# Relative position bias of a two-layer block: products with the table as stationary side, and rows repeated by DMAs

## The chip, the cores and the metric

The kernel runs on one core of one Trainium2 chip. The metric is the device time of one execution in microseconds (us); less is better. The engines of a core are TensorE (PE, matrix products; its weight loads are listed as PEld), VectorE (DVE), ScalarE (ACT), GpSimd (POOL) and SyncE (SP), which here issues every DMA.

## The reference

Two blocks run one behind the other over one sequence of 512 tokens, 1024 wide. The first is a hybrid layer (sparse attention and a recurrent mixer). The second has two layers with a feed-forward each; the first of these is called layer two here. It has a differential attention of six heads with a relative position bias, and a cross attention to 256 memory tokens. What is computed of the bias:

```python
def t5_bucket(rel):                     # 32 buckets by signed distance
    ...
def diff_attention(q, k, v, qk_norm_g, lam_vecs, out_norm_g, rel_bias, lam_init):
    ...
    lam = jnp.exp(jnp.sum(lv[0] * lv[1])) - jnp.exp(jnp.sum(lv[2] * lv[3])) + lam_init
    table = rel_bias.astype(jnp.float32)          # [32 buckets, 6 heads]
    def attend_block(args):
        qb, b_idx = args
        q_pos = b_idx * Q_BLOCK + jnp.arange(Q_BLOCK)
        logits = jnp.einsum('bhmqd,bhmkd->bhmqk', qb, k).astype(jnp.float32)
        bias = table[t5_bucket(key_pos[None, :] - q_pos[:, None])]
        logits = logits + jnp.transpose(bias, (2, 0, 1))[None, :, None]
        ...
```

The bias of a head depends on the distance between key and query alone, so 640 values of a head (a line) hold all that a block of 128 queries needs; query row p reads the line from another place.

## The kernel before

Every engine runs its own program, written out ahead of time. In layer two there are two streams of work: the dense one (projections, output products, feed-forward, in steps) and the side one (norms, bias, key norms, memory attention, differential attention, in steps). A hand-written list `plan` of ones and zeros says in which order each engine takes its next dense step (1) or its next side step (0); `weave` follows it on all five engines. The order on an engine never changes at run time: an instruction whose semaphore isn't there holds all that is behind it.

**The dense stream.** Weights come in tiles of 128x1024 (512 KB) through a ring: SP loads a tile into one of 3 raw buffers (`Ring.load`, L171), VectorE rounds it into one of 4 high slots (`Ring.round`, L180), GpSimd subtracts to give the low part (`Ring.rest`, L187), and PE multiplies (`product`, L206 to L208: three products for each pair of operands). In `Projection`, a job uses one or two tiles. At the first step of a job that starts with tile n, SP asks for loads up to tile n + 6 and VectorE for rounding up to tile n + 3; a load of tile n waits until tile n - 3 has been split (`s_lo`), rounding waits for the load and for the products of tile n - 4. A feature job of one tile has 4 dense steps, each six products of 128x512 on PE; the job of the values has two tiles and 8 steps of twelve products of 128x256. The tiles of `w_diff` are taken in the order mq (2 tiles), then for each head queries and keys, and behind the queries and keys of heads 0, 2 and 4 two tiles of values. When the bias begins, two steps of the first head's query tile have gone when the bias begins.

**The side stream** is, in order: `Opening` (13 steps), the norm `Gained` (10), `Bias` (9), `MemoryKeys` twice (2 each: squares on ScalarE, a sum on PE, logarithm and exponential on ScalarE, the product on VectorE), `MemoryAttention` (15: two for the query norms, then score steps), `DiffAttention`, a norm.

**The bias.** VectorE copies the 32x6 table into `spread`, each entry 128 times (L1707). For each head PE multiplies `spread` of that head (stationary, 32x128) with the one-hot matrix `bucket` (moving, 32x640) in two parts of 512 and 128 columns (L1696); since all columns of the stationary side are the same, all 128 rows of the result are the head's line. VectorE copies the result to one of two `row` buffers (L1718), SP writes it to scratch memory in HBM (`put`, L1671) as 128 rows of 640, and reads it back (`fetch`, L1677) with a row step of 639 instead of 640, so that row p of `strip` starts at another place of the line. Lambda is made by a small product (L1700) and an exponential (L1731). `DiffAttention.combine` (L2183) adds `strip` to the scores; its first unit waits until all six lines have been written.

Elsewhere, in the first layer, four DMAs copy 64 partitions to the other 64, 128 KB each (`l1a_other<-l1c_ct`, L654 and L655, issued from 229.66 to 231.51 us).

Of the kernel before, what the change touches and what calls it, by code (L numbers as in the profile page):

```python
# [26 lines left out]
P = 128  # L27
# [5 lines left out]
HD = 64  # L33
# [19 lines left out]
DH = 6  # L53
# [3 lines left out]
RB = 32  # L57
LAM_INIT = 0.8 - 0.6 * math.exp(0.0)
REL = 640
# [14 lines left out]
class Memory:  # L74
# [11 lines left out]
    def sems(self, *names):  # L86
        got = [self.nc.alloc_semaphore(f"{self.tag}_{n}") for n in names]
        self.stack.callback(SPENT.extend, got)
        return got
# [524 lines left out]
class Sparse:  # L614
# [12 lines left out]
    n = len(order)  # L627
# [889 lines left out]
class Opening:  # L1517
# [3 lines left out]
    n = 13  # L1521
# [119 lines left out]
class Bias:  # L1641
# [3 lines left out]

    n = DH + 3

    def __init__(self, nc, tag, k, shelf, strip, lam, banks, small, banks_free):
        self.nc, self.k, self.strip, self.lam = nc, k, strip, lam
        self.table, self.bucket = shelf.sb("table", [RB, DH]), shelf.sb("bucket", [RB, REL])  # L1650
        self.row, self.lv = shelf.sb("row", [P, 2, REL]), shelf.sb("lv", [1, 2, 2, HD])
        self.spread = shelf.sb("spread", [RB, DH, P])
        self.prod, self.dot = shelf.sb("prod", [1, 2, HD]), shelf.sb("dot", [1, 2])
        self.e = shelf.sb("e", [P, 2])
        self.line = nc.dram_tensor("bias_line", (DH, P, REL), F32, kind="Internal").ap()
        self.ps, self.pl, self.banks_free = banks, small, banks_free
        (self.i_t, self.i_b, self.i_l, self.s_b, self.s_row, l0, l1, self.s_d, self.s_pl, self.s_e, self.s_end,
         self.s_sp) = sems(nc, tag, "it", "ib", "il", "b", "row", "line0", "line1", "d", "pl", "e", "end", "spread")
        self.s_line = [l0, l1]
        self.s_strip = sems(nc, tag, *(f"strip{h}" for h in range(DH)))  # L1660
        self.parts = ((0, 512), (512, REL))
# [7 lines left out]
    def put(self, sp, h):  # L1669
        sp.wait_ge(self.s_row, 2 * h + 2)  # L1670
        sp.dma_start(self.line[h, :, :], self.row[:, h % 2, :]).then_inc(self.s_line[h % 2], 16)  # L1671

    def fetch(self, sp, h):

        sp.wait_ge(self.s_line[h % 2], 16 * (h // 2) + 16)
        src = bass.AP(tensor=self.line.tensor, offset=h * P * REL + P - 1, ap=[[REL - 1, P], [1, T]])
        sp.dma_start(self.strip[:, h % 3, :], src).then_inc(self.s_strip[h], 16)  # L1677

    def sync(self, sp):
        yield  # L1680
        for h in range(DH + 2):
            if h >= 1 and h - 1 < DH:
                self.put(sp, h - 1)
            if 3 <= h < 6:
                self.fetch(sp, h - 3)
            yield

    def tensor(self, pe):
        pe.wait_ge(self.i_b, 16)
        pe.wait_ge(self.s_sp, 1)  # L1690
        pe.wait_ge(*self.banks_free)
        for h in range(DH):
            for n, (a, b) in enumerate(self.parts):
                if h >= 1:
                    pe.wait_ge(self.s_row, 2 * h - 1 + n)
                self.nc.tensor.matmul(self.ps[n][:, 0:b - a], lhsT=self.spread[:, h, :], rhs=self.bucket[:, a:b],  # L1696
                                      start=True, stop=True).then_inc(self.s_b, 1)
            yield
        pe.wait_ge(self.s_d, 2)
        self.nc.tensor.matmul(self.pl, lhsT=self.k["ones"][0:1, :], rhs=self.dot[:, :],  # L1700
                              start=True, stop=True).then_inc(self.s_pl, 1)
        yield

    def vector(self, dve):
        nc, lv, lam = self.nc, self.lv, self.lam
        dve.wait_ge(self.i_t, 16)
        nc.vector.tensor_copy(self.spread[:, :, :], self.table[:, :].unsqueeze(2).broadcast_to([RB, DH, P])  # L1707
                              ).then_inc(self.s_sp, 1)
        dve.wait_ge(self.i_l, 16)
        nc.vector.tensor_tensor(self.prod[:, :, :], lv[:, :, 0, :], lv[:, :, 1, :], ALU.mult).then_inc(self.s_d, 1)  # L1710
        dve.wait_ge(self.s_d, 1)
        nc.vector.tensor_reduce(self.dot[:, :], self.prod[:, :, :], AX.X, ALU.add).then_inc(self.s_d, 1)
        for h in range(DH):
            for n, (a, b) in enumerate(self.parts):
                dve.wait_ge(self.s_b, 2 * h + n + 1)
                if h >= 2:
                    dve.wait_ge(self.s_line[h % 2], 16 * (h // 2))
                nc.vector.tensor_copy(self.row[:, h % 2, a:b], self.ps[n][:, 0:b - a]).then_inc(self.s_row, 1)  # L1718
            yield
        yield  # L1720
# [6 lines left out]
    def scalar(self, act):  # L1727
        for h in range(DH):
            yield
        act.wait_ge(self.s_pl, 1)  # L1730
        self.nc.scalar.activation(self.e[:, :], self.pl, ACT.Exp).then_inc(self.s_e, 1)  # L1731
        yield
# [212 lines left out]
class DiffAttention:  # L1945
# [221 lines left out]
    def combine(self, dve, n):  # L2167
        nc, N = self.nc, len(self.units)
        if n < N:
            h, t = self.units[n]  # L2170
            w = self.width(t)
            if n == 0:
                for i in range(2):
                    dve.wait_ge(self.bias.s_line[i], 16 * (DH // 2))
            if t == 0:
# [727 lines left out]
def second_layer(u, kt1, vt1):  # L2903
# [76 lines left out]
    plan += [1] * 9 + [0] + [1] * 3 + [0]  # L2980
    plan += spread(4, 13) + spread(18, 15) + [0, 1, 0, 1, 0]
    plan += spread(10, 6) + spread(14, 6) + spread(10, 7) + spread(14, 7) + spread(12, 22) + [1] * 2
# [442 lines left out]
```

## Time and profile before

| | |
|---|---|
| Time, median of 3 runs | 1934.56 us (1932.63 to 1938.84) |
| The profiled execution's own time | 1933.61 us |
| Its span | 1931.8 us |
| Mean granted clock of TensorE | 0.966 |
| Busy: PE, VectorE, ScalarE, GpSimd | 93%, 49%, 28%, 36% of the span |
| DMA, mean over the span | 74 GB/s |

The span goes from the first to the last instruction of the core; the time holds what lies around it too. The granted clock is a share of full speed. The times in the rows below are microseconds from the start of the span.

### The profile page before, as it was taken

The page shows a single profiled execution, that of the slowest core. Times are in us where ns is not written, and L with a number is a line of the kernel's source. Part 1 is how long each engine was busy: PE and PEld are TensorE (multiplying, and loading weights), DVE is VectorE, ACT ScalarE, POOL GpSimd, SP SyncE. Part 2 cuts the span into 40 slices and gives each one's busy share as a digit, 9 for nine tenths or more (in the row PEclk, how much of TensorE's full clock was granted, in tenths as well). Part 3 has the DMA queues.
Part 4 walks back from the last instruction along what each step waited for, and adds up shares of the span by engine and source line. Part 5 has one row for each costly group of instructions (what it writes and reads, how often), then busy time and mean ns, then how long its engine had stood idle before and what let it go on. Part 6 is the DMA issues. An engine that isn't in the chain of part 4 may idle for free.

```text
span 1931.8 us, 28399 instructions
## 1 busy us (share of the span) xinstructions
PE 1803.0 (93%) x11800; PEld 1444.1 (75%) x11800; DVE 955.4 (49%) x1645; ACT 542.9 (28%) x1090; POOL 704.1 (36%) x333
## 2 busy tenths in 40 slices
PE   8999888889788988986999999999999899999999
PEld 5688667777676676764888888887777588888887
DVE  6675256566644434555566654123345266555411
ACT  3111112344423154545322221003422332222100
POOL 4333100000243311321655555454323275555542
PEclk9999999998898899998999999998999899999999
DMA  5222210000131411210322233331112133332222
GB/s 175 66 87 94 65 45 3 3 2 2 35 122 63 136 36 58 68 53 22 97 93 97 97 99 98 98 99 60 55 57 67 41 100 98 99 97 95 94 96 77
DMA packets 43205, 142.48 MB, mean 74 GB/s; under 512 B 5267, under 2 KB 7077, under 8 KB 42950
## 3 DMA queue, kind: packets, MB, share of 16 engines
q1 hardware_dynamic: 43078, 140.67, 22.3%
q8 instruction: 94, 1.54, 0.3%
q14 instruction: 33, 0.27, 0.0%
HBM read 136.06 MB, written 4.06 MB: 73 GB/s over the span
## 4 chain that ended last, share of the span: by engine, by line
PE 50%; DVE 2%; ACT 2%; issue 1%; POOL 1%; DMA 0%; DVEq 0%; SPq 0%; ACTq 0%
PE b_p_bank L206 16%; PE b_p_bank L208 15%; PE b_p_bank L207 15%; PE b_p_bank L2559 0%; PE b_p_bank L2554 0%; POOL b_wlo L187 0%; PE b_p_bank L2541 0%; DVE l_sc L2183 0%; PE b_p_bank L1890 0%; DVE l_mx L2189 0%; PE b_p_bank L1866 0%; PE b_p_bank L2498 0%; PE b_p_bank L2497 0%; DVE l3t_ke L2672 0%; DMA gate_w<-in_gate_w 0%
## 5 line engine op out<-in xcount | busy, mean ns | idle before, releaser
L187 POOL TENSOR_TENSOR b_wlo<-b_raw,b_whi 128x1024 fp32r<-128x1024 f32 x238 | 582.6, 2451 | 830.7 <-DVE b_whi L180 830.7
L206 PE MATMUL b_p_bank<-b_hi,b_whi 128*128 128x512 f32 x1008 | 407.4, 404 | 7.6 <-PEq L71 6.6
L180 DVE CAST b_whi<-b_raw 128x1024 fp32r<-128x1024 f32 x238 | 182.2, 773 | 457.6 <-PE b_p_bank L208 388.0
L208 PE MATMUL b_p_bank<-b_hi,b_wlo 128*128 128x512 f32 x1008 | 397.1, 394 | 0.0
L207 PE MATMUL b_p_bank<-b_lo,b_whi 128*128 128x512 f32 x1008 | 397.1, 394 | 0.0
L206 PEld LDWEIGHTS b_p_bank<-b_hi,b_whi 128*128 128x128 f32 x1008 | 192.0, 191 | 52.9 <-issue 13.4
L207 PEld LDWEIGHTS b_p_bank<-b_lo,b_whi 128*128 128x128 f32 x1008 | 192.1, 191 | 40.8 <-issue 2.6
L208 PEld LDWEIGHTS b_p_bank<-b_hi,b_wlo 128*128 128x128 f32 x1008 | 191.9, 190 | 41.0
L206 PE MATMUL b_p_bank<-f_mhi,b_whi 128*128 128x512 f32 x352 | 136.9, 389 | 0.0
L207 PE MATMUL b_p_bank<-f_mlo,b_whi 128*128 128x512 f32 x352 | 136.9, 389 | 0.0
L208 PE MATMUL b_p_bank<-f_mhi,b_wlo 128*128 128x512 f32 x352 | 136.9, 389 | 0.0
L206 PE MATMUL l_p_bank<-b_hi,b_whi 128*128 128x512 f32 x240 | 100.2, 417 | 0.2 <-POOL b_wlo L187 0.2
L512 ACT ACTIVATE f_cv<-b_p_bank,b_taps 128x512 f32<-128x512 f32 x88 | 63.8, 776 | 110.1 <-DVE b_p_bank L460 110.1
L207 PE MATMUL l_p_bank<-b_lo,b_whi 128*128 128x512 f32 x240 | 93.8, 391 | 0.0
L208 PE MATMUL l_p_bank<-b_hi,b_wlo 128*128 128x512 f32 x240 | 93.7, 390 | 0.0
L689 POOL TENSOR_TENSOR b_lo<-l1c_ct,b_hi 128x512 fp32r<-128x512 f32 x4 | 5.0, 1272 | 211.5 <-ACT b_hi L858 211.3
L518 ACT ACTIVATE f_sg<-f_cv 128x512 f32<-128x512 f32 x44 | 27.9, 634 | 191.7 <-DVE f_cv L470 191.7
L536 POOL TENSOR_TENSOR f_mlo<-f_m,f_mhi 128x512 fp32r<-128x512 f32 x44 | 56.7, 1289 | 57.0 <-ACT f_mhi L521 57.0
L206 PEld LDWEIGHTS b_p_bank<-f_mhi,b_whi 128*128 128x128 f32 x352 | 66.1, 188 | 13.8
L207 PEld LDWEIGHTS b_p_bank<-f_mlo,b_whi 128*128 128x128 f32 x352 | 66.1, 188 | 13.8
L208 PEld LDWEIGHTS b_p_bank<-f_mhi,b_wlo 128*128 128x128 f32 x352 | 66.1, 188 | 13.6
L465 DVE SCALAR_TENSOR_TENSOR f_cv<-b_p_bank,b_taps,f_cv 128x511 f32<-128x511 f32 x88 | 62.5, 750 | 13.6 <-ACT f_cv L512 13.6
(428 smaller groups left out, 3106.4 us busy)
## 6 DMA issues: line engine op xcount, KB each, us to landing
b_raw<-in_w_up SPq DMA_DIRECT2D x88, 512.0 KB, 3.6
b_raw<-in_w_down SPq DMA_DIRECT2D x44, 512.0 KB, 3.6
b_raw<-in_w_in SPq DMA_DIRECT2D x32, 512.0 KB, 3.6
b_raw<-in_w_out SPq DMA_DIRECT2D x24, 512.0 KB, 3.6
b_raw<-in_w_gla SPq DMA_DIRECT2D x22, 512.0 KB, 3.7
b_raw<-in_w_diff SPq DMA_DIRECT2D x20, 512.0 KB, 3.7
b_raw<-in_w_mem SPq DMA_DIRECT2D x8, 512.0 KB, 3.7
all_x<-in_x SPq DMA_DIRECT2D x8, 256.0 KB, 6.0
```

The source lines that it names most:

```text
L180: self.nc.vector.tensor_copy(self.hi[:, n % SLOTS, :], self.raw[:, n % RAWS, :]).then_inc(self.s_hi, 1)
L187: self.nc.gpsimd.tensor_tensor(self.lo[:, n % SLOTS, :], self.raw[:, n % RAWS, :], self.hi[:, n % SLOTS, :].bitcast(F32), ALU.subtract).th ...
L206: nc.tensor.matmul(acc, lhsT=left[0], rhs=right[0], start=first, stop=False)
L207: nc.tensor.matmul(acc, lhsT=left[0], rhs=right[1], start=False, stop=False)
L208: return nc.tensor.matmul(acc, lhsT=left[1], rhs=right[0], start=False, stop=last)
L465: nc.vector.scalar_tensor_tensor(out=self.cv[:, b, 1:T], in0=acc[b][:, 0:T - 1], scalar=tap(4 * b + 1), in1=self.cv[:, b, 1:T], op0=ALU.mu ...
L512: nc.scalar.activation(self.cv[:, b, :], acc[b][:, :], ACT.Identity, scale=self.taps[:, j, 4 * b + 2:4 * b + 3], bias=self.taps[:, j, 4 * ...
L518: nc.scalar.activation(self.sg[:, :], self.cv[:, 1, :], ACT.Silu).then_inc(self.s_sg, 1)
L536: self.nc.gpsimd.tensor_tensor(self.m_lo[:, j - 1, :], self.m[:, :], self.m_hi[:, j - 1, :].bitcast(F32), ALU.subtract).then_inc(self.s_ml, 1)
L689: nc.gpsimd.tensor_tensor(self.lo[:, n, :], m.ct[:, CT_GN + n, :], self.hi[:, n, :].bitcast(F32), ALU.subtract).then_inc(self.s_mlo, 1)
```

## The change

The table itself becomes the stationary side: two products (512 and 128 columns) give all six lines at once, head h in partition h of the result. Two copies bring them to a `row` buffer of 6x640. Six DMAs follow, one for each head; each reads the head's line from its one partition 128 times (a source with a step of zero) and writes the same 128 rows of 640 to scratch memory as before. The copy into `spread` goes. Each line has a semaphore of its own. The bias has 4 side steps now instead of 9: products, then copies with lambda's product and the six `put`, then lambda, then three `fetch`. The plan around it is written anew: before, four dense steps lay among the thirteen side steps of bias and key norms and eighteen among the fifteen of the memory attention; now it is nine among eight, and thirteen among fifteen.

```diff
--- before.py
+++ after.py
@@ -1643,20 +1643,19 @@
 
 
 
-    n = DH + 3
+    n = 4
 
     def __init__(self, nc, tag, k, shelf, strip, lam, banks, small, banks_free):
         self.nc, self.k, self.strip, self.lam = nc, k, strip, lam
         self.table, self.bucket = shelf.sb("table", [RB, DH]), shelf.sb("bucket", [RB, REL])
-        self.row, self.lv = shelf.sb("row", [P, 2, REL]), shelf.sb("lv", [1, 2, 2, HD])
-        self.spread = shelf.sb("spread", [RB, DH, P])
+        self.row, self.lv = shelf.sb("row", [DH, REL]), shelf.sb("lv", [1, 2, 2, HD])
         self.prod, self.dot = shelf.sb("prod", [1, 2, HD]), shelf.sb("dot", [1, 2])
         self.e = shelf.sb("e", [P, 2])
         self.line = nc.dram_tensor("bias_line", (DH, P, REL), F32, kind="Internal").ap()
         self.ps, self.pl, self.banks_free = banks, small, banks_free
-        (self.i_t, self.i_b, self.i_l, self.s_b, self.s_row, l0, l1, self.s_d, self.s_pl, self.s_e, self.s_end,
-         self.s_sp) = sems(nc, tag, "it", "ib", "il", "b", "row", "line0", "line1", "d", "pl", "e", "end", "spread")
-        self.s_line = [l0, l1]
+        (self.i_t, self.i_b, self.i_l, self.s_b, self.s_row, self.s_d, self.s_pl, self.s_e, self.s_end) = sems(
+            nc, tag, "it", "ib", "il", "b", "row", "d", "pl", "e", "end")
+        self.s_line = sems(nc, tag, *(f"line{h}" for h in range(DH)))
         self.s_strip = sems(nc, tag, *(f"strip{h}" for h in range(DH)))
         self.parts = ((0, 512), (512, REL))
 
@@ -1667,35 +1666,34 @@
         sp.dma_start(self.lv[:, :, :, :].rearrange("p a b d -> p (a b d)"), k["lam"]).then_inc(self.i_l, 16)
 
     def put(self, sp, h):
-        sp.wait_ge(self.s_row, 2 * h + 2)
-        sp.dma_start(self.line[h, :, :], self.row[:, h % 2, :]).then_inc(self.s_line[h % 2], 16)
+        src = self.row[h:h + 1, :].unsqueeze(1).broadcast_to([1, P, REL])
+        sp.dma_start(self.line[h:h + 1, :, :], src).then_inc(self.s_line[h], 16)
 
     def fetch(self, sp, h):
 
-        sp.wait_ge(self.s_line[h % 2], 16 * (h // 2) + 16)
+        sp.wait_ge(self.s_line[h], 16)
         src = bass.AP(tensor=self.line.tensor, offset=h * P * REL + P - 1, ap=[[REL - 1, P], [1, T]])
         sp.dma_start(self.strip[:, h % 3, :], src).then_inc(self.s_strip[h], 16)
 
     def sync(self, sp):
         yield
-        for h in range(DH + 2):
-            if h >= 1 and h - 1 < DH:
-                self.put(sp, h - 1)
-            if 3 <= h < 6:
-                self.fetch(sp, h - 3)
-            yield
+        sp.wait_ge(self.s_row, 2)
+        for h in range(DH):
+            self.put(sp, h)
+        yield
+        yield
+        for h in range(3):
+            self.fetch(sp, h)
+        yield
 
     def tensor(self, pe):
+        pe.wait_ge(self.i_t, 16)
         pe.wait_ge(self.i_b, 16)
-        pe.wait_ge(self.s_sp, 1)
         pe.wait_ge(*self.banks_free)
-        for h in range(DH):
-            for n, (a, b) in enumerate(self.parts):
-                if h >= 1:
-                    pe.wait_ge(self.s_row, 2 * h - 1 + n)
-                self.nc.tensor.matmul(self.ps[n][:, 0:b - a], lhsT=self.spread[:, h, :], rhs=self.bucket[:, a:b],
-                                      start=True, stop=True).then_inc(self.s_b, 1)
-            yield
+        for n, (a, b) in enumerate(self.parts):
+            self.nc.tensor.matmul(self.ps[n][0:DH, 0:b - a], lhsT=self.table[:, :], rhs=self.bucket[:, a:b],
+                                  start=True, stop=True).then_inc(self.s_b, 1)
+        yield
         pe.wait_ge(self.s_d, 2)
         self.nc.tensor.matmul(self.pl, lhsT=self.k["ones"][0:1, :], rhs=self.dot[:, :],
                               start=True, stop=True).then_inc(self.s_pl, 1)
@@ -1703,20 +1701,14 @@
 
     def vector(self, dve):
         nc, lv, lam = self.nc, self.lv, self.lam
-        dve.wait_ge(self.i_t, 16)
-        nc.vector.tensor_copy(self.spread[:, :, :], self.table[:, :].unsqueeze(2).broadcast_to([RB, DH, P])
-                              ).then_inc(self.s_sp, 1)
         dve.wait_ge(self.i_l, 16)
         nc.vector.tensor_tensor(self.prod[:, :, :], lv[:, :, 0, :], lv[:, :, 1, :], ALU.mult).then_inc(self.s_d, 1)
         dve.wait_ge(self.s_d, 1)
         nc.vector.tensor_reduce(self.dot[:, :], self.prod[:, :, :], AX.X, ALU.add).then_inc(self.s_d, 1)
-        for h in range(DH):
-            for n, (a, b) in enumerate(self.parts):
-                dve.wait_ge(self.s_b, 2 * h + n + 1)
-                if h >= 2:
-                    dve.wait_ge(self.s_line[h % 2], 16 * (h // 2))
-                nc.vector.tensor_copy(self.row[:, h % 2, a:b], self.ps[n][:, 0:b - a]).then_inc(self.s_row, 1)
-            yield
+        yield
+        for n, (a, b) in enumerate(self.parts):
+            dve.wait_ge(self.s_b, n + 1)
+            nc.vector.tensor_copy(self.row[:, a:b], self.ps[n][0:DH, 0:b - a]).then_inc(self.s_row, 1)
         yield
         dve.wait_ge(self.s_e, 1)
         nc.vector.tensor_tensor(lam[:, :], self.e[:, 1:2], self.e[:, 0:1], ALU.subtract).then_inc(self.s_end, 1)
@@ -1725,8 +1717,7 @@
         yield
 
     def scalar(self, act):
-        for h in range(DH):
-            yield
+        yield
         act.wait_ge(self.s_pl, 1)
         self.nc.scalar.activation(self.e[:, :], self.pl, ACT.Exp).then_inc(self.s_e, 1)
         yield
@@ -2170,8 +2161,8 @@
             h, t = self.units[n]
             w = self.width(t)
             if n == 0:
-                for i in range(2):
-                    dve.wait_ge(self.bias.s_line[i], 16 * (DH // 2))
+                for i in range(DH):
+                    dve.wait_ge(self.bias.s_line[i], 16)
             if t == 0:
                 dve.wait_ge(self.bias.s_strip[h], 16)
                 nc.vector.memset(self.strip[0:64, h % 3, T - 64:T], NEG).then_inc(self.s_g, 1)
@@ -2978,7 +2969,7 @@
     plan = [0] + [1] * 16 + [1] * 6 + spread(10, 7)
     plan += [1, 0] * 4 + [0] + spread(26, 8)
     plan += [1] * 9 + [0] + [1] * 3 + [0]
-    plan += spread(4, 13) + spread(18, 15) + [0, 1, 0, 1, 0]
+    plan += [0, 1, 0, 1, 0, 1] + spread(6, 5) + spread(13, 15) + [0, 1, 0, 1, 0]
     plan += spread(10, 6) + spread(14, 6) + spread(10, 7) + spread(14, 7) + spread(12, 22) + [1] * 2
     plan += [1] * 5 + spread(8, 4) + [1] * 3
     plan += [1, 0] * 4 + [1] * 4 + [0] + [1] * 2 + [0]
```

## Rows read from the trace of the kernel before

**Rows 1.** The page's chain that ended last, share of the span by engine.

```profile
PE 50%; DVE 2%; ACT 2%; issue 1%; POOL 1%; DMA 0%; DVEq 0%; SPq 0%; ACTq 0%
```

**Rows 2.** Windows by stage: length, busy (xinstructions) by engine, granted clock, DMA share, GB/s.

```profile
651.80:669.70 17.90, 14.65 (x33) 7.71 (x33) 7.78 (x14) 0.00 (x0) 2.18 (x1) 0.62 0.51 169
...
669.70:684.00 14.30, 10.07 (x27) 7.07 (x27) 3.00 (x8) 9.10 (x11) 2.37 (x1) 0.76 0.27 90
```

**Rows 3.** Timeline of PE at the bias: start, us, engine, line, out<-in, count.

```profile
641.90 0.39 PE L208 MATMUL b_p_bank<-b_hi,b_wlo 128*128 128x512 f32 x1
...
642.13 0.39 PE L206 MATMUL b_p_bank<-b_hi,b_whi 128*128 128x512 f32 x1
...
651.88 1.31 PE L1696 MATMUL b_p_bank<-bi_bucket,bi_spread 32*128 32x512 f32 x4 [0.45 <-DVE bi_spread L1707]
...
663.21 0.80 PE L206 MATMUL b_p_bank<-b_hi,b_whi 128*128 128x512 f32 x1
...
665.51 0.63 PE L208 MATMUL b_p_bank<-b_hi,b_wlo 128*128 128x512 f32 x1
...
669.49 0.28 PE L1700 MATMUL b_p_bank<-bi_dot,all_ones 1*128 1x2 f32 x2
```

**Rows 4.** Timeline of VectorE at the bias: table copy, first row copies.

```profile
649.65 2.13 DVE L1707 COPY bi_spread<-bi_table 32x768 f32<-32x768 f32 x1
...
654.36 0.86 DVE L1718 COPY bi_row<-b_p_bank 128x512 f32<-128x512 f32 x2
```

**Rows 5.** Timeline of PE and VectorE: key sum, memory attention, diff attention.

```profile
674.14 1.02 PE L1767 MATMUL b_p_bank<-l_sqb,all_heads 128*128 128x512 f32 x2
...
685.27 1.95 PE L1853 MATMUL b_p_bank<-all_heads,l_sqb 128*128 128x2 f32 x16 [0.43 <-ACT l_sqb L1813]
...
689.77 1.12 PE L1866 MATMUL b_p_bank<-l_kt,l_mq 64*128 64x256 f32 x4
...
693.26 0.70 PE L1866 MATMUL b_p_bank<-l_kt,l_mq 64*128 64x256 f32 x4 [0.74 <-ACT pr_x L1829]
...
703.96 0.70 PE L1866 MATMUL b_p_bank<-l_kt,l_mq 64*128 64x256 f32 x4
...
706.19 0.29 DVE L1925 TENSOR_TENSOR om_om<-b_p_bank,l_rsm 128x128 f32<-128x128 f32 x1 [0.46 <-PE b_p_bank L1890]
...
707.49 0.70 PE L1866 MATMUL b_p_bank<-l_kt,l_mq 64*128 64x256 f32 x4
...
717.00 1.29 DVE L180 CAST b_whi<-b_raw 128x1024 fp32r<-128x1024 f32 x2
...
740.53 0.49 PE L2103 MATMUL b_p_bank<-l_qk 64*128 64x128 f32 x4 [3.79 <-DVE l_qk L2139]
```

**Rows 6.** Timeline of SP's DMA issues: the weight loads around the bias.

```profile
620.76 33.57 SPq L171 DMA_DIRECT2D b_raw<-in_w_diff  x9
...
675.50 74.56 SPq L171 DMA_DIRECT2D b_raw<-in_w_diff  x7
```

**Rows 7.** DMA issues: out<-in, count, KB each, median us to landing.

```profile
all_x<-in_x SPq DMA_DIRECT2D x8, 256.0 KB, 6.0
...
b_raw<-in_w_diff SPq DMA_DIRECT2D x20, 512.0 KB, 3.7
...
bias_line<-bi_row SPq DMA_DIRECT2D x6, 320.0 KB, 2.3
...
l_strip<-bias_line SPq DMA_DIRECT2D x6, 256.0 KB, 3.3
...
bi_table<-in_table SPq DMA_DIRECT2D x1, 0.8 KB, 1.6
```

**Rows 8.** Windows of 1 us with heavy DMA (columns as in rows 2).

```profile
231.00:232.00 1.00, 0.74 (x2) 0.49 (x3) 0.00 (x0) 0.99 (x2) 0.00 (x0) 1.00 0.90 215
...
671.00:672.00 1.00, 1.00 (x3) 0.75 (x3) 0.00 (x0) 0.80 (x1) 0.00 (x0) 0.50 0.85 335
```

**Rows 9.** The page's DMA queue of the program: packets, MB, share.

```profile
q1 hardware_dynamic: 43078, 140.67, 22.3%
```

## Prediction

> **What bounds the kernel now.** I read the page's chain first: of the chain of work that ended last TensorE (PE) holds half, far ahead of any other engine, and DMA 0% [rows 1]. So a change pays only if it takes time out of PE's order or fills a place where PE waits. Next I cut the stretch around the change into stages [rows 2]. From 651.8 to 669.7 us, where the bias is made, PE works at a mean granted clock of 0.62 of full speed (of its two levels, 1.2 and 2.4 GHz, mostly the lower); from 669.7 to 684 us it is busy 10.07 of 14.3 us, so 4.2 us are waits. The reader should see two kinds of loss there: slow work and waiting. Then the timeline, engine by engine [rows 3 to 6], and last the DMAs [rows 7 to 9].
>
> I call "piece" one step of the dense program: six products of 128x512, 0.23 us apart at full clock [rows 3], so 1.4 us. The tiles of w_diff are d0, d1 (mq), d2, d3 (head 0), d4, d5 (values), d6, d7 (head 1), d8, d9 (head 2). Two pieces of d2 lie ahead of the bias.
>
> **What is removed.** PE issues twelve products in `Bias.tensor`, each two in the trace; the after version issues two. They fill 651.9 to 663.2 us (11.3 us) and, behind one piece that ends at 666.1 (665.51 and its 0.63), the time to 669.8 us with the small product of lambda (3.7 us): 15.0 us [rows 3]. The first head's two took 1.3 us of that (1.31 us is four records, two products); two stay, and lambda's 0.3 us stays. A 6-column stationary side is not in the trace; I price it like the 128-column one, and even at nothing it would be 1.3 us less. Gain 13.4 us.
>
> Clock: during the bias the granted clock is at the lower level, and the six products of the piece behind it start 0.46 us apart in the mean (663.21 to 665.51, five steps) instead of 0.23 [rows 3]. That piece and about as many behind lambda's product, thirteen in all, lose 0.2 us each: 2.6 us. With two bias products between dense pieces I expect the upper level to hold. Gain 2.6 us.
>
> VectorE loses a 2.13 us copy (L1707) and ten of twelve row copies, 0.86 us for two [rows 4]; none is on the path once PE no longer waits for them. I cost them at nothing: dense pieces cover them. The two copies left keep their length along the free axis, so 0.86 us.
>
> **What the new plan moves.** Between the bias and the memory attention there were four pieces for thirteen side steps; now there are nine for eight. The five more fill the waits of the two key norms, whose chain ScalarE-PE-ScalarE-VectorE makes PE wait. Worked through: bias products 651.7 to 653.0; six side steps with five pieces and lambda to 660.5, where the first key sum starts. From there the chain needs the same 11.1 us to the query sums (674.14 to 685.27), so 671.6, then some 1.5 for these and 1.4 for a piece: first score of the memory attention at 674.5, against 689.77 [rows 5], 15.3 us sooner. The stretch from there to the first score of the diff attention (740.53) was 50.8 us; it loses four pieces (5.7 us) and gains one place without a piece, where PE waits 0.7 us for ScalarE (as at 693.26): 45.8, ending at 720.3. In all 20.2 us sooner. Checked by parts: 13.4 + 2.6 + 4.2 of filled waits = 20.2. The steps of the memory attention are 3.53 us (703.96 to 707.49), and PE is full in them, so a piece moved out is time out.
>
> **What is added.** Six DMAs (`put`) are issued back to back once both row copies are done, at about 656 us. Each writes the same 320 KB as before, but reads them 128 times from one partition's 2560 bytes, where the old one read 128 partitions. No row of before has such a source. Bounds: the old put landed in 2.3 us [rows 7], so six need at most 14 us if the source does not matter. Against that low end speak rows 8: from 231 to 232 us the first layer's copies between halves (64 partitions to 64, L654) keep the DMA engines busy for 0.90 of the time and move 215 GB/s, 239 per full share; from 671 to 672 us the old put of head 5, from 128 partitions, moves 335 at 0.85, 394 per full share. Engines that are busy but slower stand in line at the partitions: that is my reading, which these rows bear out but don't prove. At the far end, one partition serves at the pace of one of the sixteen engines: 394/16 = 24.6 GB/s gives 13.3 us for 327,680 bytes, 80 us for six; by the whole run, whose DMAs all go through one queue, q1 (140.67 MB in 22.3% of sixteen engines' span, 20.4 GB/s each [rows 9]) 96 us. The old put's own data time, its 2.3 us less the 1.6 of the tiny table [rows 7], is 0.7 us on sixteen engines, so 11.2 us on one and 67 us for six. The 64-partition copies say that the source counts, so I take the far side, and the middle of 67 and 80: 73 us.
>
> The Trainium skill, page "SBUF — State Buffer", section "Door 1: The DMA port swizzle", says that a DMA's rate goes with how many of sixteen ports its partitions reach, about 27.2 GB/s each, and that partitions 0 to 3 share one; rows 8 agree in direction for 64 partitions. By that the six take an estimated 72 us and the sum below would be 1954 us.
>
> **Who waits for the puts.** SP issues all DMAs, in the order of its program, into that one queue, and eight 256 KB loads issued together took 6.0 us each where a lone one of that size took 3.3 [rows 7]: they stand behind each other. Behind the puts comes the load of d9, issued when d6 is split (about 660 us), then the three `fetch`, which hold SP until lines 0 to 2 have landed, then the loads of d10 and on. Up to d8 all were loaded by 654.3 us [rows 6]: that is the cover. In before d9 was issued at 675.5 [rows 6] and cast at 717 [rows 5], over 35 us of slack. In after, the cast of d9 is the fifteenth piece from the bias, behind the fifth score step of the memory attention. That step's scores come at 674.5 + 14.2 (689.77 to 703.96) less one piece, 687.3; VectorE's part of it ends 2.5 us later, the cast of d8 takes 0.7: VectorE stands at d9 from about 690.5 us. d9 lands at 656 + 73 + 3.7 [rows 7] = 732.7. VectorE is in order: the next score maxima wait behind the cast, ScalarE's exponentials for them, and PE, after one more piece and one score step, for those. The stall is 42.2 us. When it ends the strips and d10 land within some 5 us and are needed later, so nothing else is late. The clock falls in the stall (cost up to 2.6 us), while PE is a piece ahead (1.4): I take 0.
>
> **Sum.** The profiled execution took 1933.6 us, its span 1931.8, the rest lies around it; the median of three is 1934.6. 1933.6 - 20.2 + 42.2 = 1955.6 us, 1955 rounded. The price decides: if d9 lands by 690.5, so six puts in 31 us, nothing is lost; the break-even is at 51 us.
>
> **Rivals.**
> *The source does not matter.* 14 us or less for six: all landed by 672, the full gain stays, 1933.6 - 20.2 = 1913 us. For it: each packet is 2560 bytes as before, and the destination is the same. Against it: rows 8. Chance 0.24.
> *The puts are slow, but d9 does not stand behind them*, because engines done with their shares take the load. Then the next late thing is the first diff-attention step, which needs all six lines: 656 + 73 + 2.3, and strip 0 with 3.3: 734.6 against 720.3. Stall 14, 1928 us. Against it: the 6.0 us of loads in line. Chance 0.06.
> *The puts take some 48 to 55 us*, by two partitions being read side by side: about no change, 1930 to 1940. Chance 0.06.
> *The puts take longer still*, 96 us by the run's mean or more: 1933.6 - 20.2 + 65 = 1978 and up. Chance 0.08.
> The forecast, 58 to 90 us for six, 1940 to 1973: chance 0.56.
>
> **Numbers.** A change under 0.3% (6 us) can't be told from none here. Faster: 0.24 + 0.06 = 0.30. Same: the fourth case and the low edge of the forecast, 0.06. Slower: the rest, 0.64. The range reaches from the fast rival to above the forecast's middle: 1911 to 1968 leaves out the tail of both, some 0.18. The forecast's own range is 1940 to 1973.
>
> **What would show it.** Right: the puts land 10 us or more apart and the last over 60 us after issue; VectorE's cast of d9 idles some 40 us for a DMA; the first memory score comes near 674.5 us; the clock holds 1.0 from 652 to 690. Wrong: puts landing in 2 to 4 us each, and the diff attention starting near 720 us. If the time is 1955 but the wait sits at the strips, the step on the order of the queue was wrong.

## The result and the profile after

The changed kernel takes 1956.94 us (median of 4 runs, 1955.44 to 1958.96), the kernel before, run beside it, 1934.32 us (4 runs). The ratio is 1.0114, with a 95% interval of 1.0094 to 1.0134: slower by 22.6 us, against a forecast of 1955. The profiled execution took 1956.12 us, its span is 1954.3 us. (Two executions among the experiments below, of 3502 and 7182 us, are left out of their ratios.)

PE's timeline of the changed kernel, at the points of [rows 3] and [rows 5]: bias, the piece behind it, lambda, the next piece, the two key sums, the query sums, three scores of the memory attention and the first score of the diff attention.

```profile
656.97 1.23 PE L1694 MATMUL b_p_bank<-bi_bucket,bi_table 32*6 32x512 f32 x4 [0.35 <-ACT b_col L259]
658.13 0.63 PE L206 MATMUL b_p_bank<-b_hi,b_whi 128*128 128x512 f32 x1
...
660.82 0.58 PE L1698 MATMUL b_p_bank<-bi_dot,all_ones 1*128 1x2 f32 x2
661.33 0.68 PE L206 MATMUL b_p_bank<-b_hi,b_whi 128*128 128x512 f32 x1
...
667.09 1.02 PE L1758 MATMUL b_p_bank<-l_sqb,all_heads 128*128 128x512 f32 x2
...
672.34 1.13 PE L1758 MATMUL b_p_bank<-l_sqb,all_heads 128*128 128x512 f32 x2 [1.41 <-ACT l_sqb L1746]
...
678.22 3.07 PE L1844 MATMUL b_p_bank<-all_heads,l_sqb 128*128 128x2 f32 x16 [1.89 <-ACT l_sqb L1804]
...
683.99 1.23 PE L1857 MATMUL b_p_bank<-l_kt,l_mq 64*128 64x256 f32 x4
...
687.57 0.70 PE L1857 MATMUL b_p_bank<-l_kt,l_mq 64*128 64x256 f32 x4 [0.53 <-ACT pr_x L1820]
...
736.99 1.22 PE L1857 MATMUL b_p_bank<-l_kt,l_mq 64*128 64x256 f32 x4 [34.26 <-ACT pr_x L1820]
...
766.94 0.49 PE L2094 MATMUL b_p_bank<-l_qk 64*128 64x128 f32 x4 [3.79 <-DVE l_qk L2130]
```

Read it as two distances. From the bias to the memory attention's first score it is now 27.0 us (37.9 before): a gain of 10.9. From there to the diff attention it is 83.0 us (50.8 before), and the row at 736.99 holds 34.3 of them in one wait. PE names ScalarE as the releaser, which itself was waiting; the waits of the stretch lead on (first fence), and VectorE's timeline shows the end of it (second):

```profile
ACT pr_x L1820 <- DVE l_nbm L1907: 50.6, 8, 35.2
...
PE b_p_bank L1857 <- ACT pr_x L1820: 35.7, 4, 34.3
DVE b_whi L180 <- DMA b_raw<-in_w_diff: 32.3, 1, 32.3
```

```profile
699.54 0.68 DVE L180 CAST b_whi<-b_raw 128x1024 fp32r<-128x1024 f32 x1
...
732.57 0.69 DVE L180 CAST b_whi<-b_raw 128x1024 fp32r<-128x1024 f32 x1 [32.35 <-DMA b_raw<-in_w_diff]
```

The columns of the first fence are who waited for whom, microseconds in all, times, and the longest. PE waits for ScalarE, ScalarE for VectorE's score maxima, VectorE for the load of d9. What held that load is in SP's timeline, the answer to [rows 6]:

```profile
659.31 48.07 SPq L1670 DMA_DIRECT2D bias_line<-bi_row  x6
707.42 10.51 SPq L171 DMA_DIRECT2D b_raw<-in_w_diff  x1
717.98 12.62 SPq L1676 DMA_DIRECT2D l_strip<-bias_line  x3
```

The six puts alone keep SP for 48 us, since an issue now takes 10.8 us in the median and 13.0 at most; d9, behind them in SP's program, is issued only at 707.42. A put lands 37.2 us after its issue in the median (2.3 before [rows 7]). The windows, with the columns of [rows 2], show the DMA engines and the clock:

```profile
657.00:666.00 9.00, 9.00 (x32) 6.27 (x33) 3.08 (x8) 1.98 (x3) 3.87 (x2) 0.81 0.82 134
666.00:675.00 9.00, 7.59 (x43) 5.96 (x42) 1.35 (x2) 5.90 (x7) 2.81 (x2) 1.00 0.92 27
675.00:685.00 10.00, 8.11 (x44) 7.17 (x42) 1.35 (x2) 5.34 (x7) 0.00 (x0) 0.69 0.94 28
...
708.00:716.00 8.00, 0.00 (x0) 0.00 (x0) 0.00 (x0) 0.00 (x0) 0.00 (x0) 0.50 0.93 35
```

With one source partition, 0.92 of sixteen engines are busy and move 27 GB/s, 1.8 each; the old put moved 335 GB/s at 0.85 [rows 8]. The last row is the stall: nothing works, and the granted clock is at its lower level.

### The profile page after: what moved, and what is told of

Its sections match the earlier page's. It is cut to its first block, busy times and chain, and to the rows that moved or that the text cites. A ratio compares the mean times of both kernels' runs of the same rounds, so it can differ in the third digit from the quotient of the medians.

```text
span 1954.3 us, 28342 instructions
## 1 busy us (share of the span) xinstructions
PE 1797.2 (92%) x11780; PEld 1442.7 (74%) x11780; DVE 950.0 (49%) x1634; ACT 541.9 (28%) x1090; POOL 703.8 (36%) x333
## 4 chain that ended last, share of the span: by engine, by line
PE 49%; DVE 2%; ACT 1%; issue 1%; POOL 1%; DMA 0%; DVEq 0%; SPq 0%; ACTq 0%
PE b_p_bank L206 15%; PE b_p_bank L208 15%; PE b_p_bank L207 15%; PE b_p_bank L2550 0%; POOL b_wlo L187 0%; PE b_p_bank L2545 0%; DVE l_sc L2174 0%; PE b_p_bank L2532 0%; PE b_p_bank L1881 0%; DVE l_mx L2180 0%; PE b_p_bank L2488 0%; PE b_p_bank L1857 0%; PE b_p_bank L2489 0%; DVE l3t_ke L2663 0%; ACT L2601 0%
## 5 line engine op out<-in xcount | busy, mean ns | idle before, releaser
L206 PEld LDWEIGHTS b_p_bank<-b_hi,b_whi 128*128 128x128 f32 x1008 | 191.6, 190 | 54.3 <-issue 13.3
```

What stands on the lines that cost most here:

```text
L206: nc.tensor.matmul(acc, lhsT=left[0], rhs=right[0], start=first, stop=False)
```

## The experiments

All are told with two distances of their profiled execution as well: D, from the first bias product to the first score of the diff attention, which holds all that the change touches (88.65 us before, 109.97 after), and the wait of VectorE for a weight load in it.

**e1_sixteen** gives each put sixteen source partitions. `row` has 126 partitions (21 copies of the six lines, six apart), made by the same two products.

```diff
+        nc.vector.tensor_copy(self.stack[:, :, :], self.table[:, :].unsqueeze(1).broadcast_to([RB, 21, DH])
+                              ).then_inc(self.s_stack, 1)
...
-            self.nc.tensor.matmul(self.ps[n][0:DH, 0:b - a], lhsT=self.table[:, :], rhs=self.bucket[:, a:b],
+            self.nc.tensor.matmul(self.ps[n][0:126, 0:b - a], lhsT=self.stack[:, :, :], rhs=self.bucket[:, a:b],
...
-        src = self.row[h:h + 1, :].unsqueeze(1).broadcast_to([1, P, REL])
+        src = self.row[h:16 * DH:DH, :].unsqueeze(1).broadcast_to([16, 8, REL])
...
```

> The table's six columns stand 21 times side by side in the stationary side (one small copy by VectorE more), so each line lies on 21 partitions, six apart; each put reads 16 of them and writes 8 rows from each. Theory (a single source partition is the slow place): the puts land in 2 to 4 us each, all six within some 15 us, VectorE's cast of d9 waits for no DMA, and the time is 1914 us (the 20.2 us of the prediction) to 1919 us (20.2 less the 4.4 us by which the first memory score came later, counted from the bias, than I had it). Rival (the puts are slow for another reason, the step of zero in the source or their being issued back to back): still 10 us and more each, 1950 to 1957 us.

Ratio 0.9929 (0.9905 to 0.9953), median 1922.79 us, before 1936.19. A put lands in 5.2 us in the median, SP issues all six in 6.34 us, VectorE waits for no load, D is 76.24. A window of its DMAs, and PE's rows from the bias to the first memory score:

```profile
660.00:662.00 2.00, 2.00 (x10) 1.65 (x9) 0.87 (x4) 1.71 (x2) 0.00 (x0) 1.00 1.00 339
```

```profile
654.98 1.55 PE L1695 MATMUL b_p_bank<-bi_bucket,bi_stack 32*126 32x512 f32 x4 [0.35 <-ACT b_col L259]
...
665.23 1.02 PE L1762 MATMUL b_p_bank<-l_sqb,all_heads 128*128 128x512 f32 x2
...
670.49 1.12 PE L1762 MATMUL b_p_bank<-l_sqb,all_heads 128*128 128x512 f32 x2 [1.41 <-ACT l_sqb L1750]
...
676.37 3.57 PE L1848 MATMUL b_p_bank<-all_heads,l_sqb 128*128 128x2 f32 x16 [1.89 <-ACT l_sqb L1808]
...
682.63 0.97 PE L1861 MATMUL b_p_bank<-l_kt,l_mq 64*128 64x256 f32 x4
```

The source still has a step of zero (each partition is read eight times) and the puts are still back to back, so neither makes them slow by itself: the single source partition does. But the gain is 12.4 us in D, not the 20.2 of the prediction, and the time lies above the 1914 to 1919 us expected; a put, too, takes a little longer than the 2 to 4 us expected.

**e2_old_plan** puts the plan of before around e1_sixteen.

```diff
-    plan += [0, 1, 0, 1, 0, 1] + spread(6, 5) + spread(13, 15) + [0, 1, 0, 1, 0]
+    plan += spread(4, 8) + spread(18, 15) + [0, 1, 0, 1, 0]
```

> As e1_sixteen, but with the plan of before around it: four dense steps among the eight side steps of bias and key norms and eighteen among the fifteen of the memory attention, in place of nine and thirteen. Theory (the prediction's split): the products removed and the clock are worth 16.0 us and stay, the filled waits of 4.2 us go, so 4 us slower than e1_sixteen. Rival one: the waits are filled later anyway, within 1 us of e1_sixteen. Rival two: without pieces between them the short bias and the key norms leave PE waiting for more than before, 8 us or more slower than e1_sixteen.

Ratio 0.9921 (0.9899 to 0.9943), median 1919.3 us: by the ratios the same time as e1_sixteen, as rival one had it, and not 4 us more. But D, 73.13, is 3.1 us shorter in this execution than in that of e1_sixteen with the new plan, which nothing foresaw. PE's rows at the same points:

```profile
653.13 1.58 PE L1695 MATMUL b_p_bank<-bi_bucket,bi_stack 32*126 32x512 f32 x4 [0.35 <-ACT b_col L259]
...
660.15 1.38 PE L1762 MATMUL b_p_bank<-l_sqb,all_heads 128*128 128x512 f32 x2
...
665.75 1.13 PE L1762 MATMUL b_p_bank<-l_sqb,all_heads 128*128 128x512 f32 x2 [2.83 <-ACT l_sqb L1750]
...
671.63 1.95 PE L1848 MATMUL b_p_bank<-all_heads,l_sqb 128*128 128x2 f32 x16 [1.99 <-ACT l_sqb L1808]
...
675.40 1.23 PE L1861 MATMUL b_p_bank<-l_kt,l_mq 64*128 64x256 f32 x4
```

From the first key sum to the query sums it takes 11.5 us here and 11.1 in e1_sixteen, however many pieces lie between: ScalarE's chain sets that (four pieces there, three here). Ahead of the first key sum, where PE waits for nothing, e1_sixteen has three pieces more and takes 10.25 us against 7.02; from its query sums to the first score it takes 6.26 us against 3.77, at a granted clock of 0.67 from 673 to 683 us. Those two differences are 5.7 us; the 0.3 us between the sums and the score steps, which with fewer pieces in them take 2.3 us less, leave 3.1.

The 2.5 us behind the query sums are not the new plan's alone. e4_six_places below has the same plan, its clock is at the upper level there, and it takes 3.41 us (673.92 to 677.33). The windows of e1_sixteen (first) and e4_six_places (second):

```profile
673.00:683.00 10.00, 8.11 (x43) 7.68 (x43) 1.35 (x2) 5.48 (x7) 0.00 (x0) 0.67 0.16 54
```

```profile
670.00:680.00 10.00, 7.77 (x61) 6.90 (x60) 2.27 (x5) 6.89 (x10) 0.33 (x1) 1.00 0.78 55
```

**e3_four_near** gives each put four source partitions, neighbours: each line stands on 16 partitions in a row, of which four are read.

```diff
...
-        src = self.row[h:h + 1, :].unsqueeze(1).broadcast_to([1, P, REL])
+        src = self.row[16 * h:16 * h + 4, :].unsqueeze(1).broadcast_to([4, P // 4, REL])
...
```

> Each line lies on 16 partitions in a row; each put reads four neighbours of them (16h to 16h+3) and writes 32 rows from each. Theory one (four neighbours share one way out, as the page of the Trainium skill that the prediction named says): six puts take some 69 us as with one partition, 1955 to 1958 us. Theory two (each partition has its own limit): a quarter, some 17 us for six, no wait at d9, 1914 to 1920 us.

Ratio 1.0015 (0.9997 to 1.0032), median 1938.01 us: between the two. D is 92.14, the wait at d9 16.34 us. A window of it, and VectorE's row:

```profile
665.00:675.00 10.00, 8.53 (x50) 6.77 (x48) 1.47 (x3) 7.12 (x8) 2.43 (x2) 1.00 0.24 29
...
685.00:695.00 10.00, 9.06 (x72) 7.53 (x71) 3.59 (x13) 4.59 (x14) 0.00 (x0) 1.00 0.24 69
```

```profile
712.99 0.69 DVE L180 CAST b_whi<-b_raw 128x1024 fp32r<-128x1024 f32 x1 [16.34 <-DMA b_raw<-in_w_diff]
```

Four neighbours give no more than one partition did, 29 GB/s, as theory one says. But only 0.24 of the engines serve such puts, and later the rate more than doubles at the same share: that fits puts of different lines, 16 partitions apart, that overlap. Theory one did not foresee it.

**e4_six_places** reads one partition for each put, but six far apart.

```diff
...
-        src = self.row[h:h + 1, :].unsqueeze(1).broadcast_to([1, P, REL])
+        src = self.row[19 * h:19 * h + 1, :].unsqueeze(1).broadcast_to([1, P, REL])
...
```

> Each put again reads one partition 128 times, but the six puts read partitions 0, 19, 38, 57, 76 and 95 in place of 0 to 5. Theory (the queue works the puts off one behind the other, so only one place is read at a time): some 69 us for six, 1955 to 1958 us. Rival (the puts overlap, and were slow because all six lay on neighbours): 12 to 25 us for six, 1914 to 1922 us.

Ratio 0.9975 (0.9957 to 0.9993), median 1928.38 us, again between: D is 83.18, the wait at d9 9.05. Two windows of it:

```profile
657.00:663.00 6.00, 6.00 (x27) 4.97 (x28) 1.61 (x4) 1.98 (x3) 2.39 (x1) 1.00 0.97 42
...
690.00:697.00 7.00, 5.54 (x38) 4.20 (x38) 1.89 (x6) 1.69 (x5) 2.36 (x1) 1.00 0.75 76
```

The rate rises from 42 to 76 GB/s: the puts overlap in part. A likely reading is that an engine done with its share of one put goes on to the next, at another place; that was only argued. The six took an estimated 43.5 us (first issue at 654.85, d9 cast at 702.08, less 3.7 for its own load). That is a little under the 48 to 55 us of the prediction's third rival.

**e5_four_far** is e3_four_near with the four partitions four apart.

```diff
-        src = self.row[16 * h:16 * h + 4, :].unsqueeze(1).broadcast_to([4, P // 4, REL])
+        src = self.row[16 * h:16 * h + 16:4, :].unsqueeze(1).broadcast_to([4, P // 4, REL])
```

> As e3_four_near (each put reads four partitions and writes 32 rows from each), but the four are 16h, 16h+4, 16h+8 and 16h+12 in place of four neighbours. In e3_four_near a packet of 2560 bytes went at a quarter of the DMA engines' share (0.20 to 0.27 from 660 us on) and 25 GB/s. Theory (neighbours share one way out, and the few engines that serve such a put stood in line at it): now each of the four goes at an engine's own pace, six puts in 20 to 25 us, no wait at d9, 1917 to 1923 us. Rival (a put with four source rows is served by a quarter of the engines, and that alone made it slow): as e3_four_near, d9 waits some 16 us, 1935 to 1940 us.

Ratio 0.9927 (0.9903 to 0.9952), median 1920.09 us, D is 76.14, and d9 is not waited for. A window of it:

```profile
657.00:662.00 5.00, 5.00 (x24) 4.13 (x23) 1.45 (x3) 1.58 (x2) 2.40 (x1) 1.00 0.25 93
```

The same share of the engines, 0.25, moves 93 GB/s instead of 29. So not the number of engines but the place of the four partitions made e3_four_near slow: neighbours share one way out. The Trainium skill, page "SBUF — State Buffer", section "Door 1: The DMA port swizzle", says so and gives 27.2 GB/s for a port; the traces agree, with 27 GB/s from one partition (the changed kernel) and 29 from four neighbours (e3_four_near).

**e6_one_way** is e4_six_places with six partitions in two groups, 32 apart.

```diff
+        at = (0, 1, 32, 3, 34, 35)[h]
+        src = self.row[at:at + 1, :].unsqueeze(1).broadcast_to([1, P, REL])
```

> As e4_six_places (one source partition for each put), but the six partitions are 0, 1, 32, 3, 34 and 35, which by the Trainium skill's page SBUF - State Buffer all share one way out. Theory (that table holds here): the puts can't overlap, some 70 us for six, d9 waits 30 to 36 us, 1953 to 1960 us. Rival (32 partitions further on is another way out): they overlap in part as in e4_six_places, d9 waits 5 to 16 us, 1926 to 1939 us.

Ratio 1.0129 (1.0091 to 1.0168), median 1958.05 us, D is 113.08. A window of it, and VectorE's row:

```profile
687.00:697.00 10.00, 9.72 (x73) 7.85 (x71) 3.35 (x13) 5.07 (x15) 1.74 (x1) 1.00 0.92 29
```

```profile
730.08 0.69 DVE L180 CAST b_whi<-b_raw 128x1024 fp32r<-128x1024 f32 x1 [34.90 <-DMA b_raw<-in_w_diff]
```

No overlap, 27 to 29 GB/s to the end. Distance alone does not help. By the Trainium skill's table in the section "Door 1: The DMA port swizzle" of the page "SBUF — State Buffer", partitions 0 to 3 and 32 to 35 share a port; the six of them read here behave so.

**e7_d9_first** is the changed kernel with the puts behind the load of d9 in SP's program.

```diff
     def sync(self, sp):
         yield
-        sp.wait_ge(self.s_row, 2)
-        for h in range(DH):
-            self.put(sp, h)
         yield
         yield
+        sp.wait_ge(self.s_row, 2)
+        for h in range(DH):
+            self.put(sp, h)
         for h in range(3):
```

> The changed kernel with one thing moved: the six puts are issued two side steps later, right ahead of the three fetches, so that the load of d9 lies ahead of them in SP's program. The puts stay as slow. Theory (the queue is worked off in order, and VectorE stands at whatever load lies behind the puts): no wait at d9; the wait moves to the next tile, d10, whose load lies behind the puts: VectorE comes to it 18 us later than to d9, the puts end some 3 us later, so some 20 to 28 us of wait there; 1942 to 1952 us. Rival one (the load of d10 comes through, only the first step of the diff attention waits for the lines): 1926 to 1936 us. Rival two (the order of the queue is of no account, d9 waits as before): 1953 to 1960 us.

Ratio 1.0073 (1.0048 to 1.0098), median 1951.86 us, D 101.97. SP's and VectorE's rows:

```profile
626.01 40.85 SPq L171 DMA_DIRECT2D b_raw<-in_w_diff  x10
666.91 48.05 SPq L1670 DMA_DIRECT2D bias_line<-bi_row  x6
```

```profile
699.88 1.29 DVE L180 CAST b_whi<-b_raw 128x1024 fp32r<-128x1024 f32 x2
743.71 0.69 DVE L180 CAST b_whi<-b_raw 128x1024 fp32r<-128x1024 f32 x1 [22.74 <-DMA b_raw<-in_w_diff]
```

d8 and d9 are cast together without a wait, and d10, now first behind the puts, is 22.74 us late, inside the 20 to 28 expected. VectorE stands at whatever load lies behind the puts.

**e8_pool_queue** is the changed kernel with the puts issued by GpSimd, through a queue of its own.

```diff
     def gpsimd(self, pool):
+        yield
+        pool.wait_ge(self.s_row, 2)
+        for h in range(DH):
+            self.put(pool, h)
...
-        sp.dma_start(self.line[h:h + 1, :, :], src).then_inc(self.s_line[h], 16)
+        self.nc.gpsimd.dma_start(self.line[h:h + 1, :, :], src).then_inc(self.s_line[h], 16)
```

> The changed kernel with the six puts issued by GpSimd instead of SP, so that they go through another queue than the loads of the weights. The puts stay as slow. Theory (d9 waited for its place in the queue, not for the engines): d9 lands in time or a few us late, the next late thing are the lines and strips, 1918 to 1936 us. Rival one (the DMA engines themselves are held by the slow packets, whichever queue they come from): d9 still waits 20 us and more, 1945 to 1960 us. Rival two (GpSimd's own program is held while the queue is full, as SP's was for 48 us): PE waits for a low part of the weights that GpSimd makes, 1945 us and more, with the wait at b_wlo.

Ratio 1.0099 (1.0062 to 1.0136), median 1953.88 us, D 109.29. GpSimd's, SP's and VectorE's rows:

```profile
649.87 3.25 POOL L1670 DMA_DIRECT2D bias_line<-bi_row  x6 [0.30 <-DVE bi_row L1708]
```

```profile
616.62 40.84 SPq L171 DMA_DIRECT2D b_raw<-in_w_diff  x10
```

```profile
722.23 0.69 DVE L180 CAST b_whi<-b_raw 128x1024 fp32r<-128x1024 f32 x1 [31.07 <-DMA b_raw<-in_w_diff]
```

GpSimd is held for 3.25 us only, so rival two falls. SP is free and has issued d9 by 657.5 us, yet it lands 65.1 us later. That is about as long as the slowest put took (69.4 us). Rival one holds: a place in another queue did not help while the engines were busy with the slow packets. Why an engine does not take d9's packets between the others is open.

**e9_between** takes e1_sixteen and lays the pieces where PE waited.

```diff
-    plan += [0, 1, 0, 1, 0, 1] + spread(6, 5) + spread(13, 15) + [0, 1, 0, 1, 0]
+    plan += [0, 0, 1, 0, 0, 0, 0, 1, 1, 1, 0, 0, 1, 1] + spread(16, 15) + [0, 1, 0, 1, 0]
```

> As e1_sixteen (fast puts), with the pieces laid where PE waited: one piece behind lambda's product, none between there and the first key sum, three between the first and the second key sum, three behind the second before the query sums, sixteen among the rest; in e1_sixteen it was five ahead of the first key sum, in e2_old_plan two, and both waited 1.4 to 2.8 us for the second sum and 1.9 to 2.0 us for the query sums. Theory (the five pieces of the changed plan lay ahead of the first key sum, where PE waited for nothing): these waits go, so 3 to 4 us less than e2_old_plan from the bias to the first score of the diff attention, and 1913 to 1917 us. Rival (ScalarE's chain sets the distance of the sums and the first sum comes no sooner, or the score steps wait instead): as e2_old_plan within 1.5 us.

**e10_old_plan_again** ran beside it, and **e11_between_again** is the same kernel as e9_between, on another chip; its profile is the one read below.

> The kernel of e2_old_plan once more, on the chip of e9_between, to compare the two there: 1917 to 1921 us.

> The kernel of e9_between once more, for a profile of an ordinary execution (the one profiled there took 7182 us, at a TensorE that was slow throughout). 1911 to 1918 us; from the first bias product to the first score of the diff attention 69 to 70 us in the theory of e9_between, 72 us and more in its rival.

e9_between: ratio 0.9894 (0.9876 to 0.9912), median 1915.0 us; e10_old_plan_again on the same chip: 0.9930 (0.9914 to 0.9946), 1921.59 us; e11_between_again: 0.9883 (0.9859 to 0.9908), 1914.12 us. Of all kernels here this one is the fastest, some 20 us ahead of the kernel before. D is 68.76 in e11_between_again, just under the 69 to 70 us expected, and 71.22 in e10_old_plan_again. PE's rows of e11_between_again:

```profile
652.29 1.41 PE L1695 MATMUL b_p_bank<-bi_bucket,bi_stack 32*126 32x512 f32 x4 [0.35 <-ACT b_col L259]
...
656.58 1.13 PE L1762 MATMUL b_p_bank<-l_sqb,all_heads 128*128 128x512 f32 x2
...
661.95 1.12 PE L1762 MATMUL b_p_bank<-l_sqb,all_heads 128*128 128x512 f32 x2
...
667.84 1.95 PE L1848 MATMUL b_p_bank<-all_heads,l_sqb 128*128 128x2 f32 x16 [0.58 <-ACT l_sqb L1808]
...
671.82 1.23 PE L1861 MATMUL b_p_bank<-l_kt,l_mq 64*128 64x256 f32 x4
```

The distance from the first key sum to the query sums is as before (11.26 us), but it holds six pieces and 0.58 us of waiting; the first key sum comes 4.29 us behind the bias. As the theory says, pieces there are free, and those ahead of the first sum were not. The two times beside each other differ by 6.6 us in the medians, D by only 2.5 us; where the rest lies is not shown.

| Profiled execution | first bias product | VectorE's wait for a load | D |
|---|---|---|---|
| before | 651.88 | none | 88.65 |
| after | 656.97 | d9, 32.35 | 109.97 |
| e1_sixteen / e5_four_far | 654.98 / 651.93 | none | 76.24 / 76.14 |
| e4_six_places | 652.51 | d9, 9.05 | 83.18 |
| e3_four_near | 655.46 | d9, 16.34 | 92.14 |
| e7_d9_first | 657.03 | d10, 22.74 | 101.97 |
| e8_pool_queue | 647.63 | d9, 31.07 | 109.29 |
| e6_one_way | 651.69 | d9, 34.90 | 113.08 |

The kernels with the new plan lie near one line: D is 76.2 plus the wait, within some 3 us. (e3_four_near and e4_six_places lie below it, the two whose clock held behind the query sums.) (The first bias product, behind the same code everywhere, starts between 647.6 and 657.0 us: that much two executions differ by themselves.)

## Why the prediction was right, and where not

**The puts: right, and their price nearly.** 73 us from 656 us was taken, d9's landing worked out as 732.7. They start at 659.31, and d9 is cast at 732.57: less its own 3.7 us that is an estimated 69.6 us, nearer to the term of 67 us (one engine's pace for all the data). That the two moments agree within 0.2 us is luck: a later start and a lower price cancel. That the source counts, read off [rows 8], is shown by e1_sixteen, e3_four_near and e5_four_far; what "standing in line at the partitions" means is finer than the prediction had it: the line forms at a group of partitions.

**The wait behind them: right in place, short in size, and the sum held in part by luck.** VectorE stood at d9, as forecast, and e7_d9_first shows that the order decides which load is late. But d9's load did not stand in the queue from 660 us on: SP was held by the puts and issued it only at 707.42. (Issued early, through another queue than the puts, it came as late: e8_pool_queue.) The wait was 32.35 us, not 42.2: VectorE came to d9 at 700.22 instead of 690.5. 5.3 us of that is the later start of the bias in this execution, and 4.2 the later first memory score, counted from the bias. Yet the sum held, because the load's landing sets the end of the stretch. What is gained or lost ahead of it goes into the wait, not into the time. Two more errors cancel: counted from the bias, the puts begin 2.0 us sooner than forecast and cost 3.4 us less, and from the cast of d9 to the diff attention it takes 34.4 us instead of 29.8. So D is 109.97 where the forecast has 110.8 (651.7 to 720.3 + 42.2).

The break-even, too, held roughly. At a price of 50.1 us (e3_four_near, 659.21 to 712.99 less 3.7) there was no change clear of noise, where the prediction had 51. At 43.5 (e4_six_places) its formula gives 7.5 us less than before; 7.8 were measured by the medians, 4.8 by the ratio.

**The products removed: right.** With lambda's product they took 15.0 us before, and take 1.7 now (656.97 to 658.13 and 660.82 to 661.33): 13.3 us less, where 13.4 were forecast. Together with the 2.6 us of clock, 16.0 were forecast; with the plan of before, D falls by 15.5 us (e2_old_plan) and 17.4 (e10_old_plan_again). That sum agrees, but the clock's part is not shown by itself: in e2_old_plan the granted clock was 0.62 from 653 to 662 us, as low as before.

**The clock: wrong in its course.** It was to hold 1.0 from 652 to 690 us. The windows show 0.81 behind the bias and 0.69 from 675 to 685. The piece behind the bias takes 2.7 us (658.13 to 660.82) instead of 1.4, and the query sums take 3.07 us where [rows 5] have 1.95.

**The gain ahead of the stall: the step that failed.** Without the stall it is 12.4 us (e1_sixteen), not 20.2. From the bias the prediction has 8.8 us to the first key sum, 11.1 to the query sums, 2.9 to the first score and 45.8 to the diff attention; e1_sixteen takes 10.25, 11.14, 6.26 and 48.59. The chain between the sums was worked out rightly. The first and the third stretch, 4.8 us too long, are the clock: the piece behind the bias, and the query sums with the piece behind them. The latter take 5.8 to 6.3 us in six executions with the new plan, but 3.4 in e3_four_near and e4_six_places with the same plan; what decides it is open.

The last stretch, 2.8 us too long, falls with the sentence "PE is full in them, so a piece moved out is time out". Four pieces (5.7 us) went out of the score steps, and the stretch became only 2.2 us shorter, since PE waits there for ScalarE 1.8 us more than before (before first, e1_sixteen second) and the granted clock, 1.00 from 700 us on before, is 0.83 from 703 to 713 us, behind the longest of these waits:

```profile
PE b_p_bank L1866 <- ACT pr_x L1829: 1.5, 2, 0.7
```

```profile
PE b_p_bank L1861 <- ACT pr_x L1824: 3.3, 4, 1.6
```

And the waits of the key norms, whose filling was priced at 4.2 us, became only 1.4 us shorter. Before, PE waited 4.23 us for the second key sum (the row below) and 0.43 for the query sums [rows 5]; in e1_sixteen it waits 1.41 and 1.89. Of the pieces now ahead of the query sums, five lie ahead of the first key sum (three before), where PE waits for nothing.

```profile
679.39 1.12 PE L1767 MATMUL b_p_bank<-l_sqb,all_heads 128*128 128x512 f32 x2 [4.23 <-ACT l_sqb L1755]
```

So the new plan gains nothing: by the ratios e1_sixteen and e2_old_plan take the same time, and D is 3 to 5 us longer (76.24 against 73.13 and 71.22), of which 2.5 and 2.9 us lie behind the query sums, where the clock differs. The stall hid this.

**The rivals.** "The source does not matter" falls with e1_sixteen. "d9 does not stand behind the puts" falls: e8_pool_queue takes it out of their queue and it still comes 31 us late. That source rows are read side by side is real where the rows lie at different places (e4_six_places), and hardly at 0 to 5: the six take 69.6 us there, an estimated 72.4 in e6_one_way, and the rate rises to 35 GB/s from 708 us on, where e6_one_way stays at 27. That fits partitions 4 and 5 having another way out than 0 to 3; it was not tested by itself. One sign was badly chosen: the last put was to land over 60 us after its issue, but none took longer than 39.7 us, since SP itself was held between the issues.

## What to carry to other kernels

A DMA that repeats one partition's row is as slow as that partition's way out of the memory, however many engines serve it; let the products that make the row leave copies of it on partitions with ways out of their own, four of them were enough here. Before issuing a slow DMA, look up which load comes next on the same engines and when it is needed: from there on the load's landing sets the time, and gains ahead of it are lost. Work laid into a schedule fills a wait only between the instruction that starts the other engine's chain and the one that needs its end; ahead of the first it delays both. And work taken out of a stretch is time out only until another engine's chain sets the stretch's length.

## What the runs showed of the hardware that was not expected

SP's issue itself is held when slow DMAs stand before it: 8.0 us for one in the mean (48.07 us for six), against 1.1 us in e1_sixteen (6.34 for six). GpSimd, issuing the same six, was held for 3.25 us in all, but the weight load in the other queue waited all the same, 65.1 us to landing. And a put with four source partitions occupied 0.24 of the sixteen engines, one with sixteen partitions or with a single one nearly all of them.
